# A hybrid layer step on 8 cores: the first stage takes two weight tiles side by side through the slabs of the input

### What does this kernel compute?

```
h = rmsnorm(x);  proj = h @ w_in                      # 1024 x 3328, float32
q, k, v, pr = split(proj)                             # attention: 512 each, the rest for the recurrence
m = pr + (shifted(pr) - pr) * mu_shift
r, k, v, xw, xa, xg = split(m)                        # 512, 512, 512, 64, 64, 128
decay from tanh(xw) @ w2,  a from xa @ a2,  g = sigmoid(xg) @ g2
y = wkv_scan(r, decay, k, v, ...)                     # recurrence, one state per head
x = x + rmsnorm(concat(attention, y) @ w_o);  ConvFFN;  per-layer embedding
```

### What was edited?

Tile 16 moves to the second place of the list and goes through the slabs beside tile 24, one slab behind it: at step s TensorE does slab s of tile 24, then slab s - 1 of tile 16. That makes six pieces that fill at once; three of them, and tile 25's piece, lie in banks of `prep`, which is otherwise used for the mean and later for the gates (`home`, `left`). The products of the mean for the first two pieces stand ahead of tile 16's last slab, the third behind it, each with its own signal. Tile 16's weights are rounded (`round_up(1)`, `residue(1)`) after the first slab instead of after the last; its fetch stands one place earlier, ahead of the second slab of X. Tile 20's weights (`round_up(3)`, `residue(3)`) are rounded between the second and the third root and ahead of the second reciprocal.

```
-TILES = (24, 25, 16, 20, 12, 17, 21, 13, ...
+TILES = (24, 16, 25, 20, 12, 17, 21, 13, ...
+FIRST_FREE = 2 * len(FULL) + 1
...
+        home = lambda n: proj[:, n] if n < 4 else prep[:, (0, 1, 3)[n - 4]] if n < FIRST_FREE else proj[:, (n - FIRST_FREE) % 4]
+        left = lambda n: n - FIRST_FREE + 1 if n < FIRST_FREE + 4 else n - 3
...
                 sp.dma_start(X[:, k % 3], x_view[:, k]).then_inc(loaded[k % 3], 16)
-                if k == 1:
+                if k == 0:
                     fetch(1)
...
+            def first_tiles():
+                for step in range(KD + 1):
+                    if step == KD:
+                        pe.wait_ge(S["summed"], KD)
+                        pe.wait_ge(S["made"], 2)
+                        mean(0)
+                        mean(1)
+                    for t in range(2):
+                        k = step - t
+                        if k < 0 or k >= KD:
+                            continue
+                        if k == 0:
+                            pe.wait_ge(S["residued"], t + 1)
+                        if t == 0:
+                            pe.wait_ge(S["low"], k + 1)
+                        for n in range(first_piece[t], first_piece[t + 1]):
...
+            first_tiles()
+            pe.wait_ge(S["rooted"], 1)
+            mean(2)
+            for t in range(2, MT_IN):
                 products(t)
...
                 nc.scalar.activation(sq[:, k % 2], X[:, k % 3], ACT.Square).then_inc(S["squared"], 1)
-            round_up(1)
-            round_up(2)
-            act.wait_ge(S["mean"], 1)
+                if k == 0:
+                    round_up(1)
             for n, (at, size) in enumerate(FULL):
+                if n == 2:
+                    round_up(3)
+                act.wait_ge(S["mean"], n + 1)
...
             for t in range(MT_IN):
-                if t >= 2:
+                if t >= 3:
                     round_up(t + 1)
...
                 dve.wait_ge(S["multiplied"], n + 1)
+                if n == 1:
+                    residue(3)
...
+                if k == 0:
+                    residue(1)
...
-            residue(1)
-            residue(2)
             for t in range(MT_IN):
-                if t >= 2 and t != EARLY:
+                if t >= 3 and t != EARLY:
                     residue(t + 1)
```

More of the change, by code:

```diff
@@ L245, in products @@
                     _, at, size = pieces[n]
-                    pe.wait_ge(S["evicted"], n - 3) if n >= 4 else None
+                    if n == FIRST_FREE - 1:
+                        pe.wait_ge(S["rooted"], 2)
+                    else:
+                        pe.wait_ge(S["evicted"], left(n))
                     for k in range(KD):
-                        last = nc.tensor.matmul(proj[:, n % 4, 0:size], raw[:, t % RAW, k], H[:, k, at - G_COLS[0]:at - G_COLS[0] + size],
+                        last = nc.tensor.matmul(home(n)[:, 0:size], raw[:, t % RAW, k], H[:, k, at - G_COLS[0]:at - G_COLS[0] + size],
                                                 start=(k == 0), stop=(k == KD - 1))
@@ L253, in products, with mean @@
                 pe.wait_ge(S["residued"], sth[t] + 1)
-                if t == 0:
+                for n in range(first_piece[t], first_piece[t + 1]):
+                    _, at, size = pieces[n]
+                    pe.wait_ge(S["evicted"], left(n))
                     for k in range(KD):
-                        pe.wait_ge(S["low"], k + 1)
-                        for n in range(first_piece[1]):
+                        for q, (w, x) in enumerate(((wh, Hh), (wh, Hl), (wl, Hh))):
+                            last = nc.tensor.matmul(home(n)[:, 0:size], w[:, b, k], x[:, k, at:at + size],
+                                                    start=(k == 0 and q == 0), stop=(k == KD - 1 and q == 2))
+                    last.then_inc(S["multiplied"], 1)
+            def mean(n):
+                at, size = FULL[n]
+                nc.tensor.matmul(prep[:, 2 + n % 2, 0:size], big[:, 0:P], acc[:, at:at + size], start=True, stop=True)                    .then_inc(S["mean"], 1)
+            def first_tiles():
[13 more added lines that the diff above has]
+                            pe.wait_ge(S["low"], k + 1)
+                        for n in range(first_piece[t], first_piece[t + 1]):
                             _, at, size = pieces[n]
                             for q, (w, x) in enumerate(((wh, Hh), (wh, Hl), (wl, Hh))):
-                                last = nc.tensor.matmul(proj[:, n, 0:size], w[:, 0, k], x[:, k, at:at + size],
+                                last = nc.tensor.matmul(home(n)[:, 0:size], w[:, t, k], x[:, k, at:at + size],
                                                         start=(k == 0 and q == 0), stop=(k == KD - 1 and q == 2))
@@ L264, in products @@
                                 last.then_inc(S["multiplied"], 1)
[L265 to L274, removed]
             def split_product(dst, lhsT, rhs, width, sem):
@@ L285, in first_products @@
                 if q == 0:
+                    pe.wait_ge(S["evicted"], FIRST_FREE)
                     pe.wait_ge(S["const_in"], 80)
@@ L310, in local_products @@
                 last.then_inc(S["g"], 1)
-            for t in range(MT_IN):
+            first_tiles()
+            pe.wait_ge(S["rooted"], 1)
+            mean(2)
+            for t in range(2, MT_IN):
                 products(t)
[L314 to L320, removed]
                 for q in range(NQ):
@@ L402, in _ @@
                 nc.scalar.activation(sq[:, k % 2], X[:, k % 3], ACT.Square).then_inc(S["squared"], 1)
[L403 to L405 removed]
+                if k == 0:
+                    round_up(1)
             for n, (at, size) in enumerate(FULL):
[L407 removed]
+                if n == 2:
+                    round_up(3)
+                act.wait_ge(S["mean"], n + 1)
+                nc.scalar.activation(R[:, at:at + size], prep[:, 2 + n % 2, 0:size], ACT.Sqrt, bias=epsc[:, 0:1]).then_inc(S["rooted"], 1)
             for t in range(MT_IN):
[L409 removed]
+                if t >= 3:
                     round_up(t + 1)
@@ L450, in evict @@
                     dst = kT[:, tile - 4, here] if 4 <= tile < 8 else vT[:, tile - 8, here] if tile >= 8 else qT[:, tile]
-                tt(dst, proj[:, n % 4, 0:size], R[:, here], ALU.mult).then_inc(S["evicted"], 1)
+                tt(dst, home(n)[:, 0:size], R[:, here], ALU.mult).then_inc(S["evicted"], 1)
             def mix(t):
@@ L610, in _ @@
             tt = nc.gpsimd.tensor_tensor
-            pool.wait_ge(S["mean"], 1)
+            pool.wait_ge(S["mean"], 3)
             nc.gpsimd.memset(V[:, :, T:TP], 0.0).then_inc(S["cleared"], 1)
```

4 lines of the change are left out of this document (2 added, 2 removed).

### What did one profiled run look like?

How to read it: one execution, slowest core, us unless ns; L and a number is a source line. 1 busy time by engine, 2 the same in 40 slices (tenths; PEclk the granted TensorE clock), 3 DMA queues, 4 the chain that set the end, 5 groups by cost and what they waited for, 6 DMA issues and landing times. The chain is left out here.

```text
span 698.3 us, 18889 instructions; the slowest of 8 cores (684.9 to 698.3 us)
## 1 busy us (share of the span) xinstructions
PE 621.5 (89%) x8155; PEld 590.0 (84%) x8155; DVE 389.9 (56%) x795; ACT 252.8 (36%) x520; POOL 96.9 (14%) x176
## 2 busy tenths in 40 slices
PE   3689999999899998779888899787789999999994
PEld 3589999999899997778788899665579999999993
DVE  4775488788888723557566686274312355550033
ACT  5742154442543300324333334155514433231132
POOL 0000034345244510001221100200000011100000
PEclk9999999999999999899999999999889999999997
DMA  7621123444223327953432300120023998889831
GB/s 217 173 92 63 59 54 105 131 110 118 75 82 132 136 91 173 219 193 94 124 109 75 99 12 4 43 40 0 1 53 107 316 344 281 281 273 276 277 134 33
DMA packets 49555, 90.78 MB, mean 130 GB/s; under 512 B 8512, under 2 KB 30400, under 8 KB 49472
## 3 DMA queue, kind: packets, MB, share of 16 engines
q1 hardware_dynamic: 45504, 75.91, 37.2%
q0 software_dynamic: 3968, 13.66, 5.4%
HBM read 78.63 MB, written 10.92 MB: 128 GB/s over the span
## 5 line engine op out<-in xcount | busy, mean ns | idle before, releaser
L272 PE MATMUL fr_proj<-fr_Hh,fr_wh 128*128 128x344 f32 (+2 forms) x416 | 133.8, 322 | 1.8 <-DVE fr_cur L451 1.8
L272 PE MATMUL fr_proj<-fr_Hl,fr_wh 128*128 128x344 f32 (+2 forms) x416 | 131.5, 316 | 0.0
L272 PE MATMUL fr_proj<-fr_Hh,fr_wl 128*128 128x344 f32 (+2 forms) x416 | 131.4, 316 | 0.0
L1575 PE MATMUL tl_acc<-tl_xg,weights 128*128 128x136 f32 x704 | 82.5, 280 | 1.0 <-DMA weights<-dram_w_up 0.9
L1575 PEld LDWEIGHTS tl_acc<-tl_xg,weights 128*128 128x128 f32 x704 | 82.0, 190 | 1.4 <-ACT tl_ples L1626 1.0
L272 PEld LDWEIGHTS fr_proj<-fr_Hh,fr_wh 128*128 128x128 f32 x416 | 78.5, 189 | 4.8 <-issue 4.6
L272 PEld LDWEIGHTS fr_proj<-fr_Hl,fr_wh 128*128 128x128 f32 x416 | 78.4, 189 | 0.2
L272 PEld LDWEIGHTS fr_proj<-fr_Hh,fr_wl 128*128 128x128 f32 x416 | 78.4, 188 | 0.0
L1022 ACT ACTIVATE rc_z<-rc_lz 128x256 f32<-128x256 f32 x64 | 24.6, 384 | 74.1 <-DVE rc_um L961 68.4
L337 ACT ACTIVATE fr_wh<-fr_raw 128x1024 fp32r<-128x1024 f32 x21 | 22.2, 1058 | 66.0 <-PE fr_proj L272 59.6
L1575 PE MATMUL tl_acc<-tl_G,weights 128*128 128x134 f32 x352 | 41.6, 277 | 0.0
(11 more groups left out here) (316 smaller groups left out, 1231.1 us busy)
## 6 DMA issues: line engine op xcount, KB each, us to landing
weights<-dram_w_up SPq DMA_DIRECT2D x44, 512.0 KB, 5.8
fr_raw<-dram_w_in SPq DMA_DIRECT2D x26, 512.0 KB, 4.3
rc_chunk<-dram_rw SPq DMA_DIRECT2D x7, 1024.0 KB, 10.7
weights<-dram_w_down SPq DMA_DIRECT2D x16, 448.0 KB, 4.8
fr_X<-dram_xT SPq DMA_DIRECT2D x8, 515.0 KB, 5.6
weights<-dram_w_o SPq DMA_DIRECT2D x8, 512.0 KB, 9.8
weights<-dram_w_down SPq DMA_DIRECT2D x8, 512.0 KB, 4.7
weights<-dram_w_gate SPq DMA_DIRECT2D x8, 512.0 KB, 5.5
```

Of the source, the lines that this page charges most:

```text
L272: last = nc.tensor.matmul(proj[:, n % 4, 0:size], w[:, b, k], x[:, k, at:at + size], start=(k == 0 and q == 0), stop=(k == KD - 1 and q == 2))
L1575: last = nc.tensor.matmul(out, ring[:, n % W_RING, k], x, start=(k0 + k == 0), stop=(k0 + k == KTOTAL[kind] - 1))
```

### What were the times without the change?

| | us |
|---|---|
| median of 3 runs (702.82 to 704.18) | 704.17 |
| the profiled execution | 700.42 |
| its span on the slowest core, core 3 | 698.3 |
| spans of the 8 cores | 684.9 to 698.3 |
| TensorE busy, core 3 | 621.5 |
| first stage on core 3: first matmul of tile 24 / mean / tile 25 / tile 16 | 11.74 / 31.80 / 35.16 / 39.01 |
| end of the projection, start of the recurrence on TensorE | 260.8 / 262.3 |

### What was predicted before the run?

TensorE was taken as the bound, busy 621.5 of 698.3 us. Tile 17 4.6 us sooner, less 0.4 for the clock, gave -4.2 us: 704.17 - 4.2 = 700.0 us, range 696.5 to 703.0.

### Did it help?

The edit saved 0.60% of the run time.

The changed kernel takes 699.57 us, the median of 22 runs (697.52 to 720.96); the kernel before, on the same chip, takes 704.82, also the median of 22. The ratio is 0.9940, with a 95% interval of 0.9921 to 0.9958, so the change saves 4.2 us, between 3.0 and 5.6. The ratio leaves out runs in which half of the chip was disturbed; the medians don't. The profiled execution took 698.36 us (before 700.42).

What follows compares the result with a forecast made beforehand.

Steps and rivals of the forecast that it cites:

- Slabs: First stage, slabs of X: TensorE starts step 1 at 14.95 us and should wait for no later slab.
- Cold start, 0.7: First matmuls, slow pace behind 14.95 us: costs 0 to 1.7 us, taken as 0.7.
- Mean and reciprocal: Behind the slabs: first reciprocal waits for one mean product, 0.56 us, plus 0.85, and starts at 37.0.
- Tile 20: Behind the first reciprocal and eviction: TensorE can start at T + 4.05, waits 0.3 us, runs 11.4 us.
- The wait for tile 12: Behind tile 20: TensorE, ready at T + 15.4, waits 3.2 us for weights that ScalarE and VectorE finish at T + 18.6.
- the rival without a new wait (695): Chain behind the roots: shorter than forecast, no waits for tiles 12 and 17, gain 9.2 us, 695.0; chance 0.10.
- Tile 17 and the clock, 1.5 + 0.4: Behind tile 12: TensorE waits 1.5 us for tile 17's weights; a lower clock behind the new waits costs 0.4.
- the slower rival (711): Tiles 12 and 17: the clock stays low through tile 17, whose 11.4 us become 22.8, about 711 us; chance 0.06.
- The sum at tile 17: End of the chain behind the roots: tile 17 starts at 59.8 us on core 3 instead of 64.42, 4.6 sooner.
- no wait further on moves relative to TensorE, so this is the gain that is handed on.: Behind tile 17: ScalarE and VectorE catch up during its 11.4 us, so the 4.6 us gain carries on.
- The rival "given back": Gates' elementwise chain sets the pace from slot 5, or first slabs come late; TensorE waits elsewhere, 704; chance 0.09.
- the rival with start and clock at their late ends (1.9): Start and new waits: slow matmuls until 18.34 and a full low-clock spell, gain 1.9 us, 702.3; chance 0.12.

Runs made afterwards that it cites:

- the repeat: The same changed kernel measured again on another chip, against the kernel before: ratio 0.9988 [0.9952, 1.0023].
- The kernel with the filled wait: The change plus 12 throwaway products on TensorE behind tile 20, in its wait for tile 12's weights; against the kernel before: ratio 0.9973.
- the pair without the store's wait: Kernel before and change, each with ScalarE's keep waiting for the store of V only where it writes V; against the kernel before: 0.9981 and 0.9962.
- three pairs: Kernels without and with throwaway products ahead of the first slabs, ratios to the kernel before: 0.9988 and 1.0036, 0.9913 and 0.9953, 0.9878 and 0.9907.
- the third pair: The change with tiles 12 and 17 rounded early and the wait for V's store moved, without and with early throwaway products, against the kernel before: 0.9878, 0.9907.
- the first pair: The change without and with 36 throwaway products ahead of slab 0 and six ahead of step 1, against the kernel before: 0.9988 and 1.0036.

### Why was the prediction right, and where it was not?

The time was forecast at 700.0 and came out at 699.57, with a gain of 4.2 us in both. That they agree this closely is luck: the repeat gives 0.8 us, and the steps fall short of the forecast in the very execution that was profiled. Up to tile 17 the mechanism holds, with the start mis-sized; the step behind it, that the gain is handed on whole, failed. Point by point, on core 3 (T is the start of the first reciprocal, 37.0 in the forecast and 38.45 in the run):

- **Slabs.** Step 1 was forecast at 14.95 and came at 15.04, and no later slab is waited for, on any core. Right.
- **Cold start, 0.7.** Mis-sized. Half pace lasts to 19.3, so the mean starts at 36.99, not 35.55: the term was 2.1 us, above my bound of 1.7, which I took from core 4 of the old kernel. By core the mean starts at 35.1 to 37.9.
- **Mean and reciprocal.** The first reciprocal follows the mean's start by 1.46 (forecast 0.56 + 0.85 = 1.41). Right, and the old slow spell over the mean is gone.
- **Tile 20.** T + 4.04 with a wait of 0.29; forecast T + 4.05 and 0.3. Right.
- **The wait for tile 12.** T + 18.64 and 2.96 us; forecast T + 18.6 and 3.2. The chain of nine links held, which rules out the rival without a new wait (695). The tanh starts 1.30 us after the start of its table load. The Trainium skill, "ScalarE: Activation LUTs", What ACT_TABLE_LOAD costs, adds a drain of about 1380 ns; this row, like the one before, has no room for it.
- **Tile 17 and the clock, 1.5 + 0.4.** From tile 12's start to tile 17's I had 2.66 + 1.5 + 0.4 = 4.56 us. The mean of the cores is 4.5, and core 3 has 5.24. On all eight cores of this profile the low clock stretches tile 12 over the wait ahead of tile 17, so that wait is not seen. The kernel with the filled wait parts the two: with the clock up tile 17 starts 3.99 behind tile 12, so the chain was worth 1.3 and the clock 0.5 on the mean, near my 1.5 and 0.4, and 1.25 on core 3. The rule of the Trainium skill that I had weighed ("TensorE: Matmul & The Clock Gate", Part 1: the clock halves when the engine has idled) agrees with the fall on these eight cores. The lower level ended with tile 12 or a few matmuls into tile 17, so the slower rival (711) did not come. A sum in that rival is off by a factor of two: a gain of 4.2 us is undone by 4.2 us of full-speed work at the lower level, not by 8.4.
- **The sum at tile 17.** Forecast 59.8, measured 62.33: 1.45 from the start and 1.1 from the wait and the clock on this core. The mean over the cores, 61.0, is 3.3 sooner instead of 4.2, and the gains by core, forecast at 3 to 6 us, are 1.8 to 5.0.
- **"no wait further on moves relative to TensorE, so this is the gain that is handed on."** This step failed. TensorE's wait for `fr_ta` near 185 us, which I had read in the earlier trace rows as a fixed 1.9, comes from a store and varies from core to core: from tile 17's start to that of the last products the changed kernel takes 192.8 to 192.9 us on the three cores that don't wait there and up to 196.4 with the wait and the low clock behind it. In the profiled pair 1.0 of 3.3 us was lost on this way; without the store's wait 0.1 of 3.8. I had named new waits between 75 and 260 us as a sign of being wrong, and core 5 has one of 1.7 us there that it did not have before. The rival "given back" named the gates' elementwise chain, where the wait does sit, but not what holds it up.

At the recurrence core 3 shows 1.2 us (261.10 against the forecast of near 258), less than the rival with start and clock at their late ends (1.9), both of which came on this core. On the mean of the cores the profiled pair shows 2.3 us of the forecast 4.2, the repeat's profile 4.1 and the pair without the store's wait 3.7; the forecast lies just above all three. And the time of the slowest core doesn't follow the recurrence's start closely: the first measurement gives 4.2 us beside 2.3, the repeat 0.8 beside 4.1, and the two kernels without the store's wait differ by 1.3 us (0.9981 and 0.9962) for their 3.7. The recurrence's own length differs between cores by more than these gains (181.8 to 189.7 us in the kernel before, 182.5 to 189.7 in the change), so what is won at its start can be lost or added to behind it.

### What carries over to other kernels?

When TensorE's waits are filled with other matmuls, list what those matmuls used to hide: here the chain behind the roots came into the open, and moving two roundings in that chain brought tile 17 forward by 5.6 us, the change itself by 3.3. A short wait far behind the change, which differs from core to core, is to be followed to its first releaser before a gain is called handed on; that one came from a wait asked for too early. And a pace seen in a stage with waits is no bound on how long it lasts without them: the slow start ended at 18.3 us on the core that I took it from, and at up to 20.5 in the change.

### What did the runs show that was not expected?

- The half pace of the first matmuls (0.287 us instead of 0.158) lasted until 15.4 to 20.5 us, by core, and is not in the granted clock, which reads 1.00 there. Throwaway products ahead of it remove it.
- Removing it did not pay in any of three pairs: the recurrence 200 us later became longer (186.1 to 189.3, 187.4 to 192.3, 185.1 to 191.7 on the mean of the cores). On the mean of the cores TensorE's idle time in it grows by 1.4, 2.8 and 3.3 us in the three pairs and its time at the lower clock by 2.1, 3.0 and 6.4, half of which is lost; together that is most of the difference. What lengthens the waits is open. In the third pair the cores start the recurrence within 1.0 us of each other (250.1 to 251.1, against 250.3 to 252.4 without), so they might compete for their transfers; but in the first pair they start further apart with the throwaway products (254.7 to 261.6) than without (254.2 to 259.0), and it is longer all the same.
- A wait of some 3 us was followed by the lower clock on all eight cores of the changed kernel, but on six of eight in its repeat; filling it with throwaway products kept the clock up.
